# Chained VectorE steps split, ScalarE's tables loaded by hand, and all engine orders planned anew

**Profile.** One profiled execution on the slowest core, in us unless ns is written; L12 is line 12 of the kernel. 1 busy time (PEld: TensorE's weight loads), 2 busy tenths in 40 slices (PEclk: granted clock), 3 DMA queues, 4 the chain that ended last, 5 costly groups with the idle time before them and its releaser, 6 DMA issues.

```text
span 3905.5 us, 61289 instructions; the slowest of 8 cores (3861.0 to 3905.5 us)
## 1 busy us (share of the span) xinstructions
PE 3666.5 (94%) x17826; PEld 1673.6 (43%) x17826; DVE 2516.2 (64%) x3690; ACT 2166.4 (55%) x3247; POOL 344.0 (9%) x594
## 2 busy tenths in 40 slices
PE   5899999977899999999999999889999999999999
...
DVE  4688888875566776767766675576555555545433
ACT  5577778782374756566565654575543443434211
...
PEclk8899999997999999999999999999999999999999
DMA  9877777679997899989888866576667666666553
GB/s 177 161 162 162 164 163 165 149 182 234 199 254 212 240 261 240 266 233 268 231 260 236 260 223 203 185 221 212 239 205 246 209 207 223 223 231 201 198 174 115
DMA packets 365587, 819.40 MB, mean 210 GB/s; under 512 B 37760, under 2 KB 145488, under 8 KB 359376
## 3 DMA queue, kind: packets, MB, share of 16 engines
...
## 4 chain that ended last, share of the span: by engine, by line
PE 65%; DVE 9%; issue 8%; ACT 8%; DMA 7%; SPq 1%; another core or an unknown queue 1%; POOL 1%; DVEq 0%; ACTq 0%; POOLq 0%
PE pfall L485 41%; PE pfall L639 15%; PE pfall L611 4%; DVE xm L993 2%; PE pfall L565 2%; PE pfall L551 2%; DMA YA<-guth 1%; ACT xm L846 1%; PE pfall L620 1%; SPq L1392 1%; DVE ib L1012 1%; DMA wr<-WB 1%; ACT ra L824 1%; DMA xr<-x 1%
## 5 line engine op out<-in xcount | busy, mean ns | idle before, releaser
L485 PE MATMUL pfall<-hTa,wr 128*128 128x512 bf16 x2816 | 623.6, 380 | 12.3 <-DVE ff L1155 5.4
L639 PE MATMUL pfall<-wr,ff 128*128 128x512 bf16 x2816 | 616.8, 380 | 13.5 <-DVE ff L1155 13.5
L485 PE MATMUL pfall<-hTb,wr 128*128 128x512 bf16 x2816 | 619.5, 380 | 5.1 <-ACT hTb L910 2.9
L639 PEld LDWEIGHTS pfall<-wr,ff 128*128 128x128 bf16 x2816 | 275.4, 98 | 346.6 <-issue 19.7
L485 PEld LDWEIGHTS pfall<-hTa,wr 128*128 128x128 bf16 x2816 | 274.0, 98 | 347.6 <-issue 25.6
L485 PEld LDWEIGHTS pfall<-hTb,wr 128*128 128x128 bf16 x2816 | 275.5, 98 | 339.1 <-issue 8.8
L485 PE MATMUL pfall<-h,wr 128*128 128x512 bf16 x1664 | 375.7, 383 | 10.8 <-ACT gu L884 5.3
L1146 DVE SCALAR_TENSOR_TENSOR sgf<-sgf,pfall 128x512 f32<-128x512 f32 x176 | 120.5, 686 | 301.7 <-ACT sgf L926 301.7
L1021 DVE TENSOR_TENSOR_SCAN ib<-ra,car,ib 128x512 f32<-128x512 f32 x224 | 287.5, 1284 | 23.7 <-DVE ib L1012 0.5
L926 ACT ACTIVATE sgf<-pfall 128x512 f32<-128x512 f32 x176 | 103.8, 595 | 298.3 <-PE pfall L485 287.2
L485 PE MATMUL pfall<-hT,wra 128*128 128x512 bf16 x1024 | 235.1, 384 | 19.2 <-DMA wra<-WB 11.8
(11 more groups left out here) (207 smaller groups left out, 5356.8 us busy)
## 6 DMA issues: line engine op xcount, KB each, us to landing
...
ya<-YA SPq DMA_DIRECT2D x128, 256.0 KB, 6.5
...
```

What stands on the lines that cost most here:

```text
L485: ins = e.matmul(out, lhsT=w(k), rhs=h[:, k, lo:lo + TT], start=(k == 0), stop=(k == KC - 1))
L639: ins = e.matmul(P.psum(first), lhsT=P.ff[f][:, s * 128:(s + 1) * 128], rhs=w[:, f - 4 * ch, :], start=(f == 0), stop=(f == FC - 1))
```

**Starting point.**

| | before |
|---|---|
| median of 3 runs | 3917.54 us (3893.83 to 4280.25) |
| span of the profiled execution, slowest core | 3905.5 us (cores 3861.0 to 3905.5) |
| TensorE busy | 3666.5 us, 94% |
| VectorE busy | 2516.2 us, 64% |
| ScalarE busy | 2166.4 us, 55% |
| mean granted clock of TensorE, slowest core | 0.979 |
| chain that ended last | PE 65%, DVE 9%, issue 8%, ACT 8%, DMA 7% |

**Task.**

```python
for l in range(2):
    h = rmsnorm(x, norm1_g[l])
    z = h @ w_in[l]                                   # u | v | lru_x | lru_gate | gate_A | gate_B
    u, v = gelu(z_u), layernorm(gelu(z_v))
    y_a = u * (w_s @ v_in_chunks_of_128 + b_s)        # 8 groups of 128 columns
    xc  = conv_b + sum(shift(z_x, k) * conv_w[k] for k in range(4))
    for d in (forward, backward):
        r, i = sigmoid(blockdiag(xc, w_r[d])), sigmoid(blockdiag(xc, w_i[d]))
        a  = exp(-8 * r * softplus(-lam[d]))
        h_d[t] = a[t] * h_d[t-1] + sqrt(1 - a[t]**2) * i[t] * xc[t]      # a scan
    y_b = (h_fwd + h_bwd) * gelu(z_g)
    x = x + (sigmoid(z_gA) * y_a + sigmoid(z_gB) * y_b) @ w_out[l]
    h = rmsnorm(x, norm2_g[l])
    x = x + (silu(h @ w_gate[l]) * (h @ w_up[l])) @ w_ffn_out[l]
return rmsnorm(x, final_g)
```

**Change tried.** The steps `cv`, `i2`, `a2` and `y` are split into their single instructions, each a step of its own in VectorE's list. ScalarE's tables are loaded by hand: `table_loads` walks ScalarE's list, and the load is written ahead of the step's waits. The lists of all engines and stages are written anew, and the waits are adapted; one wait (`op` of the tile before, layer 1) is added to `m4`.

```diff
+def table_loads(order):
+    needs = {"gt": AF.Tanh, "tg": AF.Tanh, "tb": AF.Tanh, "sg": AF.Tanh, "ex": AF.Exp, "kx": AF.Exp,
+             "gg": AF.Gelu_apprx_tanh, "gu": AF.Gelu_apprx_tanh, "gv": AF.Gelu_apprx_tanh, "sr": AF.Sqrt}
...
+    following, nxt = {}, None
+    for st in reversed(order):
+        if func[st] is not None and func[st] != AF.Tanh:
+            nxt = func[st]
+        following[st] = nxt
+    loads, now = {}, AF.Exp
+    for st in order:
+        f = func[st]
+        if f is None or f == now or (f == AF.Tanh and now in (AF.Exp, AF.Gelu_apprx_tanh)):
+            continue
+        now = f if f != AF.Tanh else AF.Gelu_apprx_tanh if following[st] == AF.Gelu_apprx_tanh else AF.Exp
+        loads[st] = now
+    return loads
...
-    for st in P.plan.order["act"]:
+    loads = table_loads(P.plan.order["act"])
+    for n, st in enumerate(P.plan.order["act"]):
         kind, key = st[0], st[1:]
+        if n == 0:
+            e.preload_act_table(AF.Exp)
+        elif st in loads:
+            e.preload_act_table(loads[st])
...
         elif kind == "cv":
-            l, j, c = key
+            l, j, c, n = key
...
+            if n == 0:
...
                 e.tensor_copy(out=zb[:, lo:lo + 3], in_=P.halo(l, j)[:, c, :]).then_inc(sem(st), 1)
-            q.wait_ge(*at("zc", l, j, c, part=2))
-            n = 1
-            for k in range(4):
-                if k != tap:
-                    q.wait_ge(*at(*st, part=n))
-                    e.scalar_tensor_tensor(...).then_inc(sem(st), 1)
-                    n += 1
+            else:
+                k = n - 1 if l == 0 else n
+                q.wait_ge(*at("zc", l, j, c, part=2))
+                q.wait_ge(*at("cv", l, j, c, n - 1))
+                e.scalar_tensor_tensor(...).then_inc(sem(st), 1)
...
         elif kind == "i2":
-            l, d, j, c = key
+            l, d, j, c, n = key
             ib, ra = P.ibof(l, d, j), P.ra
+            if n == 0:
+                q.wait_ge(*at("i1", l, d, j, c))
+                q.wait_ge(*at("sr", l, d, j, c // 4))
+                e.tensor_mul(out=ib[:, c, :], in0=ib[:, c, :], in1=P.xm(l, d, j, c)).then_inc(sem(st), 1)
+                continue
...
-            q.wait_ge(*at(*st, part=1))
+            q.wait_ge(*at("i2", l, d, j, c, 0))
             e.tensor_tensor_scan(...)
...
 # kind == "m4"
             if l == 0 and j == NT - 1:
                 q.wait_ge(*at("v", 0, j, 3, 1))
+            elif l == 1 and j > 0:
+                q.wait_ge(*at("op", 1, j - 1, 3, 1))
...
 ORDER = {
     "P": {
...
         "dve": """
-hA:0,0 hA:0,1 hA:0,2 hA:0,3 hA:1,0 hA:1,1 hz:0 kc:0 cv:0,0,0 cv:0,0,1 cv:0,0,2 cv:0,0,3 cv:0,0,4 kp:0""",
+hA:0,0 hA:0,1 hA:0,2 hA:0,3 hA:1,0 kc:0 hz:0 cv:0,0,0,0 cv:0,0,1,0 cv:0,0,0,1 cv:0,0,1,1 hA:1,1 cv:0,0,0,2
+cv:0,0,0,3 cv:0,0,2,0 cv:0,0,1,2 cv:0,0,1,3 cv:0,0,3,0 cv:0,0,2,1 cv:0,0,2,2 cv:0,0,2,3 cv:0,0,3,1 cv:0,0,4,0
+cv:0,0,3,2 cv:0,0,3,3 cv:0,0,4,1 cv:0,0,4,2 cv:0,0,4,3 kp:0""",
...
```

More of the change, by code:

```diff
@@ L674, in tensor_program @@
             raise RuntimeError(kind)
+def table_loads(order):
+    needs = {"gt": AF.Tanh, "tg": AF.Tanh, "tb": AF.Tanh, "sg": AF.Tanh, "ex": AF.Exp, "kx": AF.Exp,
+             "gg": AF.Gelu_apprx_tanh, "gu": AF.Gelu_apprx_tanh, "gv": AF.Gelu_apprx_tanh, "sr": AF.Sqrt}
+    func = {st: AF.Tanh if st == ("la", 0) else AF.Exp if st == ("la", 1) else AF.Sqrt if st[0] == "la" else
+            needs.get(st[0]) for st in order}
+    following, nxt = {}, None
[11 more added lines that the diff above has]
+    return loads
 def before(j, s, back=2):
@@ L1049, in vector_program @@
         elif kind == "a2":
-            l, j, c = key
+            l, j, c, n = key
             gu, th = (P.guth(l, j, c, t) for t in range(2))
-            q.wait_ge(*at("gm", l, j, c))
-            q.wait_ge(*at("kb", l, c // 4))
             q.wait_ge(*at("a1", l, j, c))
[L1055 to L1060, removed]
+            if n == 0:
+                q.wait_ge(*at("gm", l, j, c))
+                q.wait_ge(*at("kb", l, c // 4))
+                e.scalar_tensor_tensor(
+                    out=th.rearrange("p (s q) -> p s q", s=NS),
+                    in0=P.psum(("gm", l, j, c)).rearrange("p (s q) -> p s q", s=NS),
+                    scalar=P.cols[l][:, 88 + c:89 + c], in1=P.BS[l][:, c:c + 1, :].to_broadcast([128, NS, 128]),
+                    op0=mult, op1=add).then_inc(sem(st), 1)
+            else:
+                q.wait_ge(*at("a2", l, j, c, 0))
+                e.tensor_mul(out=gu, in0=gu, in1=th).then_inc(sem(st), 1)
         elif kind == "m1":
@@ L1098, in vector_program @@
         elif kind == "y":
-            l, j, c = key
+            l, j, c, n = key
             gu, th = (P.guth(l, j, c, t) for t in range(2))
[L1102 to L1107, removed]
+            q.wait_ge(*at("a2", l, j, c, 1))
+            if n == 0:
+                q.wait_ge(*at("m1", l, j, c))
+                q.wait_ge(*at("i2", 0, 0, j, c, 1))
+                e.tensor_mul(out=th, in0=P.ib[:, c, :], in1=P.pair(l, j, c, 0)).then_inc(sem(st), 1)
+            else:
+                q.wait_ge(*at("y", l, j, c, 0))
+                e.tensor_add(out=gu, in0=gu, in1=th).then_inc(sem(st), 1)
         elif kind in ("oa", "fr"):
@@ L1629 @@
         "pe": """
[L1630 to L1634, removed]
@@ new lines @@
+u:0,0,5 z:0,1,3 ga:0,0,5 gm:0,0,4 gb:0,0,6 z:0,1,4 g:0,0,6 ga:0,0,6 gb:0,0,7 gm:0,0,5 u:0,0,6 g:0,0,7 z:0,1,5
+u:0,0,7 ga:0,0,7 z:0,1,6 gm:0,0,6 z:0,1,7 gm:0,0,7""",
+        "act": """
+cA:1,0 gt:0,0,0,0 gv:0,0,0,0 nA:1,2 zc:0,0,7 gv:0,0,0,1 gv:0,0,1,0 xb:0,0,0,4 gv:0,0,1,1 cA:1,1 nA:1,3
+gt:0,0,0,1 xb:0,0,0,5 gt:0,0,0,2 cA:1,2 gt:0,0,0,3 nA:2,0 gv:0,0,2,0 gt:0,0,0,4 gv:0,0,2,1 cA:1,3 xb:0,0,0,6
+gv:0,0,3,0 gt:0,0,0,5 gg:0,0,0 gv:0,0,3,1 ex:0,0,0,0 ex:0,0,0,1 xb:0,0,0,7 tb:0,0,0 ex:0,0,0,2 ex:0,0,0,3
@@ new lines @@
+u:0,0,7 z:0,1,5 gm:0,0,6 ga:0,0,7 z:0,1,6 z:0,1,7 gm:0,0,7""",
+        "act": """
+cA:1,0 nA:1,2 gt:0,0,0,0 gv:0,0,0,0 cA:1,1 zc:0,0,7 gt:0,0,0,1 gv:0,0,0,1 xb:0,0,0,4 gv:0,0,1,0 gt:0,0,0,2
+gt:0,0,0,3 gv:0,0,1,1 nA:1,3 ex:0,0,0,0 xb:0,0,0,5 gt:0,0,0,4 gg:0,0,0 gv:0,0,2,0 gv:0,0,2,1 xb:0,0,0,6 cA:1,2
+gv:0,0,3,0 gv:0,0,3,1 gt:0,0,0,5 ex:0,0,0,1 ex:0,0,0,2 tb:0,0,0 ex:0,0,0,3 gu:0,0,0 sq:0,0,0,0 tb:0,0,1 gg:0,0,1
+xb:0,0,0,7 gu:0,0,1 tg:0,0,0 tg:0,0,1 gt:0,0,0,6 sr:0,0,0,0 ex:0,0,0,4 ex:0,0,0,5 ex:0,0,0,6 tb:0,0,2 gg:0,0,2
@@ new lines @@
+cA:1,3 gt:0,0,0,7 tb:0,0,3 tg:0,0,2 gg:0,0,3 gu:0,0,2 zc:0,1,0 gu:0,0,3 ex:0,0,0,7 zc:0,1,1 tg:0,0,3 sq:0,0,0,1
+sr:0,0,0,1 gg:0,0,4 tb:0,0,4 tg:0,0,4 gu:0,0,4 xb:0,0,1,0 tb:0,0,5 gu:0,0,5 gg:0,0,5 zc:0,1,2 tg:0,0,5 tb:0,0,6
+zc:0,1,3 gg:0,0,6 xb:0,0,1,1 gg:0,0,7 tb:0,0,7 tg:0,0,6 gu:0,0,6 zc:0,1,4 xb:0,0,1,2 zc:0,1,5 gu:0,0,7 tg:0,0,7
+zc:0,1,6 car:0,0,0 xb:0,0,1,3""",
+        "dve": """
+hA:1,2 cv:0,0,6,0 i1:0,0,0,0 m1:0,-1,7 bn:0,0,0,0 a1:0,-1,7 cv:0,0,6,1 y:0,-1,6,0 bn:0,0,0,1 y:0,-1,6,1
+cv:0,0,6,2 a2:0,-1,7,0 ag:0,0,0 cv:0,0,6,3 hA:1,3 bn:0,0,1,0 vn:0,0,0 i1:0,0,0,1 bn:0,0,1,1 i1:0,0,0,2
@@ new lines @@
+gb:0,0,3 ga:0,0,3 r:0,1,0,2 gm:0,0,3 g:0,0,4 r:0,1,0,3 gb:0,0,4 g:0,0,5 r:0,1,0,4 gb:0,0,5 r:0,1,0,5 r:0,1,0,6
+ga:0,0,4 u:0,0,4 ga:0,0,5 u:0,0,5 gm:0,0,4 g:0,0,6 r:0,1,0,7 g:0,0,7 gb:0,0,6 gm:0,0,5 u:0,0,6 ga:0,0,6 ga:0,0,7
+gb:0,0,7 u:0,0,7 gm:0,0,6 gm:0,0,7""",
+        "act": """
+gt:0,0,0,0 xb:0,0,0,4 gv:0,0,0,0 zc:0,0,7 gv:0,0,0,1 gt:0,0,0,1 gv:0,0,1,0 gt:0,0,0,2 ex:0,0,0,0 xb:0,0,0,5
+ex:0,0,0,1 gv:0,0,1,1 gv:0,0,2,0 gt:0,0,0,3 ex:0,0,0,2 tb:0,0,0 ex:0,0,0,3 gv:0,0,2,1 gv:0,0,3,0 gt:0,0,0,4
@@ new lines @@
+bn:0,0,2,1 cv:0,0,7,3 i1:0,0,0,5 bn:0,0,3,0 bn:0,0,3,1 i2:0,0,0,0,0 i2:0,0,0,1,0 i2:0,0,0,0,1 i2:0,0,0,1,1
+ag:0,0,2 vn:0,0,2 i2:0,0,0,2,0 ag:0,0,3 m1:0,0,1 i1:0,0,0,6 vn:0,0,3 a1:0,0,0 i2:0,0,0,2,1 i1:0,0,0,7
+i2:0,0,0,3,0 a2:0,0,0,0 a1:0,0,1 a2:0,0,0,1 i2:0,0,0,3,1 a2:0,0,1,0 y:0,0,0,0 a2:0,0,1,1 i2:0,0,0,4,0
+i2:0,0,0,4,1 i2:0,0,0,5,0 i2:0,0,0,6,0 i2:0,0,0,5,1 y:0,0,1,0 y:0,0,0,1 i2:0,0,0,6,1 m1:0,0,2 a1:0,0,2
+i1:0,1,0,0 i2:0,0,0,7,0 i2:0,0,0,7,1 a2:0,0,2,0 a1:0,0,3 a2:0,0,3,0 a2:0,0,2,1 y:0,0,2,0 y:0,0,1,1 m1:0,0,3
@@ L1761 @@
+lw:0,g,0,2 sgp:0,0,2 lw:0,gB,0,2 lxm:0,1,0,1 sya:0,0,1 sya:0,0,2 lw:0,g,0,3 lya:0,0,0 lya:0,0,1 sgp:0,0,3
+sya:0,0,3 lhf:0,0,0 sgp:0,0,4 lhf:0,0,1 lw:0,gB,0,3 lhf:0,0,2 sgp:0,0,5 lw:0,wo,0,0 lx:0,0,0 lx:0,0,1
+lw:0,wo,0,1 lw:0,wo,0,2 lya:0,0,2 sya:0,0,4 lx:0,0,2 lw:0,wo,0,3 sgp:0,0,6 sya:0,0,5 lxm:0,1,-1,0 lw:0,fi,0,0
+lx:0,0,3""",
     },
@@ new lines @@
+sq:0,1,-1,0 sg:0,0,16 sr:0,1,-1,0 sg:0,0,17 gt:0,1,-1,4 xb:0,1,-1,6 sg:0,0,18 gt:0,1,-1,5 sg:0,0,19 xb:0,1,-1,7
+ex:0,1,-1,4 sg:0,0,20 gt:0,1,-1,6 gt:0,1,-1,7 ex:0,1,-1,5 ex:0,1,-1,6 ex:0,1,-1,7 sg:0,0,21 sq:0,1,-1,1
+sr:0,1,-1,1 n1:0,0 car:0,1,-1 c1:0,0 n1:0,1 n1:0,2 c1:0,1 n1:0,3""",
+        "dve": """
+a2:0,0,6,0 i2:0,1,0,4,0 i2:0,1,0,4,1 m2:0,0,2 m1:0,0,7 a2:0,0,6,1 y:0,0,6,0 a1:0,0,7 m4:0,0,2 i2:0,1,0,5,0
+y:0,0,6,1 a2:0,0,7,0 i2:0,1,0,6,0 a2:0,0,7,1 m2:0,0,3 y:0,0,7,0 y:0,0,7,1 i2:0,1,0,7,0 m4:0,0,3 i2:0,1,0,5,1
@@ new lines @@
```

(85 more changed lines are left out.)

943 lines of the change are left out of this document (441 added, 502 removed).

**Predicted.** The prediction took TensorE to bound the kernel almost everywhere; 50 us of its waits for ScalarE and VectorE plus 10 us from lower-clock stretches made 3917 less 60, 3857 us, range 3785 to 3925.

**After the run.** The kernel now needs 6.9% more time.

The changed kernel takes 4179.77 us (median of 4 runs, 4165.11 to 4605.31) against 3912.43 us before; the ratio is 1.0694 [1.0653, 1.0735], so 6.9% slower. In some runs the cores of one die ran at a lower clock, which sets the upper ends of the spreads given here and moves some medians up; the ratios leave such runs out.

The account below looks back on a forecast made before the run.

Parts of the forecast that it names:

- TensorE bounds the kernel, and savings on other engines count only in its idle 239 us: Almost everywhere TensorE has next to no idle time; the change can win only in its idle 239 of 3905.5 us.
- Some 830 links, each an instruction right behind the one it needs, cost 0.18 us each, 150 us of VectorE: VectorE's chained steps: a link costs near 0.18 us, some 830 links about 150 us, 6% of its busy time.
- A third of 150 us of waits for ScalarE and VectorE goes, 50 us: TensorE's idle time waiting for ScalarE and VectorE results, about 150 us: a third taken as removed, 50 us.
- The table loads, about 227, fall into gaps: On ScalarE, 1.28 us table loads loaded fall into idle time before the waits; their number stays about 227.
- The stretches at a lower clock get shorter, 10 us: 850 to 1050 and 2450 to 2650 us, at clocks 0.85 and 0.92, get shorter and give about 10 us.
- The loads from memory and the steady stretches give nothing: Loads from memory, and steady stretches where TensorE has next to no idle time, contribute no gain to the sum.
- It ends slower if a step that waits is put ahead of one that TensorE needs: Finer orders lengthen chains by a 0.7 us step; pauses at two stage changes double, about 80 us, 3995 us; chance 0.08.

**Why the prediction was wrong.**

The main cause of the 6.9% is the new order of the list of transfers that SyncE issues. Weight loads stand in it behind loads and stores that wait for something, come late, and TensorE waits 160 us for weights instead of 18. The clock that is granted falls too, from 0.979 to 0.960. With nothing but that list put in another order, the changed kernel took 4002 us instead of 4180; with the old lists of all engines under the new code it took 3891 us, as before (ratio 0.9989 [0.9967, 1.0011]).

Point by point:

- *TensorE bounds the kernel, and savings on other engines count only in its idle 239 us.* Right as far as it goes. In the changed kernel the pauses ahead of VectorE's scans fell from 23.7 to 2.0 us; with the dependent instructions of each step put back to back in it they were 24.4 us again, and the time was the same (4184 against 4180 us).
- *Some 830 links, each an instruction right behind the one it needs, cost 0.18 us each, 150 us of VectorE.* About the right size. In the changed kernel four fifths of the links were taken apart; VectorE's busy time fell by 52 us (2516 to 2465), the pauses ahead of its scans by 22, and those ahead of the convolution's multiply-adds that no other engine explains by 28. That is 102 us, where the price gives 122. VectorE did get faster, and it bought nothing.
- *A third of 150 us of waits for ScalarE and VectorE goes, 50 us.* This is the first step that failed. TensorE's waits hardly fell with the new code under the old lists: for the gates' tanh 22.8 us before and 22.7 then, for the gelu 15.4 and 14.0, for ScalarE and VectorE in all 190 us (not 150) and 182. In the changed kernel they grew to 257 us. A link or a table load does take time of VectorE or ScalarE, but no run shows that TensorE's waits end on it. The third was a guess, drawn from no row.
- *The table loads, about 227, fall into gaps.* They did move ahead of the waits, where the idle time before them fell from 61 to 5 us under the old lists, and the kernel took the same time. In the changed kernel there are 241. The Trainium skill, page "ScalarE: Activation LUTs", section "Table sets: the hidden batching unit", advises to batch calls by set, not by function; here the lists were mixed more finely, and 14 loads, 18 us of ScalarE, came on top. What these 14 alone cost in time no run shows.
- *The stretches at a lower clock get shorter, 10 us.* They did not. From 850 to 1050 us TensorE was idle 67 us instead of 48, at a granted clock of 0.81 instead of 0.85. The other such stretch moved from 2450 us to 2700 us and holds 41 us of idle time instead of 34. In the steady stretch between them the clock fell from 1.00 to 0.95.
- *The loads from memory and the steady stretches give nothing.* This is the step that decided it. The prediction took the transfers as a constant, though all orders were to be planned anew, SyncE's too, and though the transfers were busy 85% of the steady stretch before. They gave nothing, but took: 142 us of new waits for weights, and in the steady 1050 to 2450 us alone 115 us of new idle time (some 100 us where the trace is complete).
- *It ends slower if a step that waits is put ahead of one that TensorE needs.* The right mechanism on the wrong engine. It was priced for VectorE's chains, as a doubling of the pauses at the two changes of stage, 80 us; these grew from 48 to 67 and from 34 to 41 us. It happened in the list of transfers, all along, and 178 us came back when that list alone was put in another order. The chance given to slower was 8%.

How the 267 us divide: by the traces TensorE's waits for weights grew by 142 us, its waits for ScalarE and VectorE by 66 us, and its busy time, at the lower clock, by some 65 us (3732 us on a core with a complete trace, against 3666). By the runs 178 us came back with the order of the transfers alone (4180 to 4002). With it and weight loads of a quarter of the bytes the kernel was 33 us above the kernel before with such loads (3900 against 3867 us).

What stays open is how the last 90 us (4002 against 3912) divide. 49 us of them are further waits for weights (67.5 against 18.4 us), which may be those of a list still not well ordered, or of engine orders that want the transfers bunched. The orders of the computing engines have some 30 us by the runs with light loads. Whether the new list of transfers would slow the kernel before as well, or only together with the new orders of the other engines, was not run.
